# Turning x and five conditioning vectors by transposes, with x scaled by tokens first

## The edit

At stage ends x is scaled by the norm factor in the layout by tokens, into `yt` (the first column group by VectorE, the other three by ScalarE), and then turned by plain transposes; the diagonal goes. ScalarE does the scale and shift of pairs 1, 3 and 5. The five units are turned by eight transposes each into banks 6 and 7, and VectorE adds each turned tile up along its free axis; one unit at a time uses the banks.

```diff
+            def turn_columns(src):
+                for c in range(KC // 2):
+                    last = pe.transpose(ps[:, 6 + c // 4, c % 4 * P:(c % 4 + 1) * P], src[:, c * P:(c + 1) * P], ident)
+                last.then_inc(columns_done, 1)
             def unit_columns(un):
-                src, pick = ((acc[:, 0, :], ones[:, 0:2]), (acc[:, 1, :], ones[:, 0:2]), (mix_row[0], sel))[un]
-                for c in range(KC // 2):
-                    last = pe.matmul(ps[:, 2, 16 * un + 2 * c:16 * un + 2 * c + 2], src[:, c * P:(c + 1) * P],
-                                     pick, start=True, stop=True)
-                if un == 2:
-                    last.then_inc(columns_done, 1)
+                if un == 0:
+                    pe.wait_ge(mix_copied, 2)
+                else:
+                    pe.wait_ge(columns_read, un)
+                turn_columns((acc[:, 0, :], acc[:, 1, :], mix_row[0])[un])
...
             def sum_columns(un):
-                for c in range(KC // 2):
-                    last = pe.matmul(ps[:, 6, 2 * c:2 * c + 2], acc[:, un % 2, c * P:(c + 1) * P], ones[:, 0:2],
-                                     start=True, stop=True)
-                last.then_inc(columns_done, 1)
+                turn_columns(acc[:, un % 2, :])
...
                 def turn_half(b, a):
-                        last = pe.matmul(ps[:, turn_bank(slot, b), c * T + a * P:c * T + (a + 1) * P],
-                                         x[:, a, k * P:(k + 1) * P], diag[:, a, :], start=True, stop=True)
+                        last = pe.transpose(ps[:, turn_bank(slot, b), c * T + a * P:c * T + (a + 1) * P],
+                                            yt[:, a, k * P:(k + 1) * P], ident)
                 def turn(b):
                     if b % 2 == 0:
-                        pe.wait_ge(x_step, 8 * j + b + 2)
-                    if b >= 4:
-                        pe.wait_ge(u_shifted, 8 * (j + 1) + b - 3)
-                    turn_pair(x, 0, b, turn_bank(slot, b), u_t)
+                        pe.wait_ge(x_scaled, 6 * j + b)
+                    if b in (5, 7):
+                        pe.wait_ge(act_shifted, 3 * j + (b - 3) // 2)
+                    elif b >= 4:
+                        pe.wait_ge(u_shifted, shifts_through(j, b - 4))
+                    turn_half(b, 0)
+                    turn_half(b, 1)
                 def ahead(s):
                     if s == 0:
-                        for a in range(2):
-                            pe.wait_ge(diag_ready, 3 + 2 * j + a)
-                            pe.wait_ge(x_step, 8 * j + a + 1)
-                            turn_half(0, a)
-                            turn_half(1, a)
+                        pe.wait_ge(first_scaled, 3 * j + 1)
+                        turn_half(0, 0)
+                        turn_half(1, 0)
+                        for b in range(2):
+                            pe.wait_ge(first_scaled, 3 * j + 2 + b)
+                            turn_half(b, 1)
+                    elif s == 1:
                         turn(2)
+                        turn(3)
                     elif s < SL - 2:
                         turn(s + 2)
...
-            def boundary(j, w0):
-                hi(w0 + 2, 2)
-                hi(w0 + 3, 3)
-                for b in range(PAIRS):
-                    pair_high(8 * (j + 1) + b, mt[b % 2])
-                    if 2 <= b < 6:
-                        hi(w0 + 2 + b, (2 + b) % SLOTS)
+            def boundary(j, w0, shift):
+                def scale_x(g):
+                    for a in range(2):
+                        cols = slice(g * GW, (g + 1) * GW)
+                        act.wait_ge(rstd_ready, 4 + 4 * j + 2 * a)
+                        act.wait_ge(x_step, 8 * j + 2 * g + a + 1)
+                        act.activation(yt[:, a, cols], x[:, a, cols], ACT.Copy, scale=r_x[:, a:a + 1]
+                                       ).then_inc(x_scaled, 1)
...
+                high(0)
+                shifted(1)
+                high(1)
+                scale_x(1)
                 hi(w0 + 2, 2)
                 hi(w0 + 3, 3)
+                for b in (2, 4):
+                    high(b)
+                    shifted(b + 1)
+                    scale_x(b // 2 + 1)
+                    hi(w0 + b + 2, (b + 2) % SLOTS)
+                    high(b + 1)
+                    hi(w0 + b + 3, (b + 3) % SLOTS)
+                high(6)
+                high(7)
...
+            def finish_columns(n, un):
+                dve.wait_ge(columns_done, n + 1)
+                dve.wait_ge(mod_ready, un)
+                col = unit_col(un)
+                rows = ps[:, 6:8, :].rearrange("p b (c f) -> p (b c) f", f=P)
+                if un == 2:
+                    rows = rows[:, :, 0:P:32]
+                dve.tensor_reduce(t8[:, :], rows, AX_X, ALU.add).then_inc(columns_read, 1)
+                dve.wait_ge(columns_read, n + 1)
+                dve.tensor_tensor(vt[:, col:col + KC // 2], t8[:, :], bT[:, col:col + KC // 2],
+                                  ALU.add).then_inc(mod_ready, 1)
...
             for t in range(25):
...
                 for k in LATE_AT.get(t, ()):
                     late_unit_slab(k)
-            finish_first()
+                if t >= 22:
+                    finish_columns(t - 22, t - 22)
...
-                dve.tensor_scalar(diag[:, a, :], ident, r_x[:, col], None, ALU.mult).then_inc(diag_ready, 1)
+                dve.wait_ge(x_step, 8 * j + a + 1)
+                for first, wide in ((0, GW),) if a == 0 else ((0, T), (T, T)):
+                    dve.tensor_scalar(yt[:, a, first:first + wide], x[:, a, first:first + wide], r_x[:, col], None,
+                                      ALU.mult).then_inc(first_scaled, 1)
...
-                for a in range(2):
-                    x_piece(j, 1, a)
...
-                shifted(0)
-                for b in range(PAIRS):
-                    if b + 1 < PAIRS:
-                        shifted(b + 1)
-                    low(b)
-                    if b < 7:
-                        lo(w0 + 1 + b, (1 + b) % SLOTS)
-                    if b in (1, 3):
-                        for a in range(2):
-                            x_piece(j, b // 2 + 2, a)
+                for b in range(0, PAIRS, 2):
+                    shifted(b)
+                    if b < 6:
+                        x_piece(j, b // 2 + 1, 0)
+                    low(b)
+                    if b:
+                        lo(w0 + b, b % SLOTS)
+                    if b < 6:
+                        x_piece(j, b // 2 + 1, 1)
+                    else:
+                        shifted(7)
+                    low(b + 1)
+                    lo(w0 + b + 1, (b + 1) % SLOTS)
```

More of the change, by code:

```diff
@@ L52 @@
 LATE_UNIT, LATE_SLOTS = 4, 3
+ACT_PAIRS = (1, 3, 5)
 DVE_FIRST = 2
@@ L196, in backbone_program @@
         late_used = sem("late_used")
-        mix_used, mix_copied, first_row_ready, columns_done, gate_spread, gate_step = (sem(n) for n in (
-            "mix_used", "mix_copied", "first_row_ready", "columns_done", "gate_spread", "gate_step"))
+        mix_used, mix_copied, first_row_ready, columns_done, columns_read, gate_spread, gate_step = (sem(n) for n in (
+            "mix_used", "mix_copied", "first_row_ready", "columns_done", "columns_read", "gate_spread",
+            "gate_step"))
         hi_ready, lo_ready, slab_used, m_used = (sem(n) for n in ("hi_ready", "lo_ready", "slab_used", "m_used"))
@@ L212, in backbone_program @@
             "ysq_ready", "yg_ready", "zsq_ready", "xz_ready", "sums_ready", "n_step", "x_step"))
+        first_scaled, x_scaled, act_shifted = sem("first_scaled"), sem("x_scaled"), sem("act_shifted")
         rows_landed, gs_ready, u_shifted, u_hi, u_ready, n_sums = (sem(n) for n in (
@@ L260, in row_of, with shifts_through @@
             return ps[:, 4 * (pg % 2) + a, :]
+        def shifts_through(j, b):
+            return 8 + 5 * j + sum(1 for p in range(b + 1) if p not in ACT_PAIRS)
         def turn_bank(slot, b):
@@ L759, in _ @@
                 if t == 21:
-                    pe.wait_ge(pt_copied, 2 * HEADS)
                     pe.wait_ge(m_used, UNIT)
@@ L763, in _ @@
                     pe.wait_ge(m_used, DVE_FIRST * UNIT)
-                    pe.wait_ge(mix_copied, 1)
                 if t >= 21:
@@ L790, in out_waits @@
                     pe.wait_ge(first_row_ready, 1)
-                    pe.wait_ge(mix_copied, 2)
+                    pe.wait_ge(pt_copied, 2 * HEADS)
                     spread_gate(0, 2)
@@ L795, in out_waits @@
                 if s == SL // 2 + 1:
+                    pe.wait_ge(columns_read, 3)
                     pe.wait_ge(late_used, UNIT)
@@ L1129, in out_stage, with shifted, high @@
                             row_squares(j, pg0 + i, i)
-            def boundary(j, w0):
+            def boundary(j, w0, shift):
+                slot = (w0 // SL + 1) % 2
+                def shifted(b):
+                    act.wait_ge(u_t, 8 * j + b + 1)
```

(65 more changed lines are left out.)

## The program it belongs to

```python
def rmsnorm(t, gain):
    tf = t * lax.rsqrt(jnp.mean(t * t, axis=-1, keepdims=True) + NORM_EPS)
    return tf * gain
def modulate(t, gain, shift, scale):
    return rmsnorm(t, gain) * (1 + scale) + shift

for l in range(DEPTH):
    sh_m, sc_m, gt_m, sh_f, sc_f, gt_f = split(silu(c) @ w_mod[l] + b_mod[l], 6)
    ux = modulate(x, g[0], sh_m, sc_m)
    mix_x = attention_and_fourier(ux) if l == 0 else short_conv_mix(ux)
    x = x + gt_m * rmsnorm(mix_x, g[1])
    x = x + gt_f * rmsnorm(sq_relu_mlp(modulate(x, g[2], sh_f, sc_f)), g[3])
```

## Where the time went without the edit

| | |
|---|---|
| median of 3 runs | 2294.62 us (2293.51 to 2298.75) |
| profiled execution | 2290.86 us, span 2289.1 us |
| TensorE (PE) busy | 2213.6 us, 97% |
| VectorE (DVE) busy | 1660.9 us, 73% |
| ScalarE (ACT) busy | 1002.0 us, 44% |
| DMA, mean share over the 16 engines | 76.7% for the main queue |
| chain that ended last | PE 87%, DVE 5%, DMA 4%, issue 2%, ACT 1% |

### One profiled run, no edit

How to read it: one execution, slowest core, us unless ns; L and a number is a source line. 1 busy time by engine, 2 the same in 40 slices (tenths; PEclk the granted TensorE clock), 3 DMA queues, 4 the chain that set the end, 5 groups by cost and what they waited for, 6 DMA issues and landing times.

```text
span 2289.1 us, 31071 instructions
## 1 busy us (share of the span) xinstructions
PE 2213.6 (97%) x11423; PEld 1825.0 (80%) x11423; DVE 1660.9 (73%) x1799; ACT 1002.0 (44%) x1233; POOL 98.8 (4%) x32
## 2 busy tenths in 40 slices
PE   7899998899999999999989999999999999999998
PEld 3478567788888888888868888878888888888887
DVE  0266666798788888888989889988887554655565
ACT  3164543544344344344444444454444443443443
POOL 0000000001010110110101101100011000000000
PEclk9899999999999999999999999999999999999999
DMA  9966977688888878889867888895887666666654
GB/s 374 357 219 234 369 263 261 233 264 271 296 278 287 295 257 302 288 269 312 300 203 276 286 294 282 275 317 180 288 288 252 193 194 184 182 194 193 204 190 150
DMA packets 253898, 592.67 MB, mean 259 GB/s; under 512 B 18082, under 2 KB 18610, under 8 KB 253234
## 3 DMA queue, kind: packets, MB, share of 16 engines
q1 hardware_dynamic: 253746, 590.63, 76.7%
HBM read 588.46 MB, written 2.10 MB: 258 GB/s over the span
## 4 chain that ended last, share of the span: by engine, by line
PE 87%; DVE 5%; DMA 4%; issue 2%; ACT 1%; SPq 0%; DVEq 0%; ACTq 0%
PE ps L517 30%; PE ps L518 15%; PE ps L580 11%; PE ps L581 11%; PE ps L582 11%; PE ps L544 2%; DMA early<-in_w_mod_dram 2%; PE ps L475 1%; DMA raw<-in_mlp_w_dram 1%; DVE wlo L1208 1%; DVE acc L1218 1%; ACT whi L878 1%; DMA mraw<-in_w_mod_dram 1%; PE ps L672 1%; PE ps L703 0%
## 5 line engine op out<-in xcount | busy, mean ns | idle before, releaser
L1208 DVE TENSOR_TENSOR wlo<-raw,whi 128x1024 fp32r<-128x1024 f32 x712 | 901.9, 1271 | 435.8 <-ACT whi L878 434.3
L878 ACT ACTIVATE whi<-raw 128x1024 fp32r<-128x1024 f32 x712 | 751.4, 1058 | 962.5 <-PE ps L582 384.5
L517 PE MATMUL ps<-u,whi 128*128 128x512 f32 x2944 | 1037.7, 397 | 7.8 <-DVE wlo L1208 4.7
L518 PE MATMUL ps<-u,wlo 128*128 128x256 f32 x2944 | 824.5, 280 | 1.4 <-issue 1.4
L517 PEld LDWEIGHTS ps<-u,whi 128*128 128x128 f32 x2944 | 553.6, 188 | 144.9 <-issue 6.7
L518 PEld LDWEIGHTS ps<-u,wlo 128*128 128x128 f32 x2944 | 556.4, 189 | 1.9 <-issue 1.8
L580 PE MATMUL ps<-whi,h 128*128 128x512 f32 x1216 | 475.9, 391 | 5.0 <-DVE wlo L1208 4.9
L581 PE MATMUL ps<-wlo,h 128*128 128x512 f32 x1216 | 474.0, 390 | 0.0
L582 PE MATMUL ps<-whi,h 128*128 128x512 f32 x1216 | 473.8, 390 | 0.0
L1218 DVE SCALAR_TENSOR_TENSOR acc<-mraw,cs,acc 128x1024 f32<-128x1024 f32 x240 | 311.2, 1297 | 6.4 <-DMA mraw<-in_w_mod_dram 6.1
L580 PEld LDWEIGHTS ps<-whi,h 128*128 128x128 f32 x1216 | 228.9, 188 | 55.8 <-DVE wlo L1208 7.7
(11 more groups left out here) (191 smaller groups left out, 1266.1 us busy)
## 6 DMA issues: line engine op xcount, KB each, us to landing
raw<-in_mlp_w_dram SPq DMA_DIRECT2D x512, 512.0 KB, 4.6
mraw<-in_w_mod_dram SPq DMA_DIRECT2D x272, 512.0 KB, 5.6
early<-in_w_mod_dram SPq DMA_DIRECT2D x96, 512.0 KB, 6.6
raw<-in_conv_w_in_dram SPq DMA_DIRECT2D x96, 512.0 KB, 5.6
raw<-in_att_w_in_dram SPq DMA_DIRECT2D x40, 512.0 KB, 5.1
raw<-in_att_w_out_dram SPq DMA_DIRECT2D x32, 512.0 KB, 5.9
raw<-in_conv_w_out_dram SPq DMA_DIRECT2D x32, 512.0 KB, 6.1
raw<-in_w_mod_dram SPq DMA_DIRECT2D x16, 512.0 KB, 6.8
```

The costliest lines, as they stand in the source:

```text
L517: pe.matmul(bank, whi[:, s % SLOTS, cols], src[:, k, :], start=(k == 0), stop=False)
L518: last = pe.matmul(bank[:, 0:T], wlo[:, s % SLOTS, cols], src[:, k, 0:T], start=False, stop=(k == KC - 1))
L878: act.activation(whi[:, s, :], raw[:, s, :], ACT.Copy).then_inc(hi_ready, 1)
L1208: dve.tensor_tensor(wlo[:, s, :], raw[:, s, :], whi[:, s, :], ALU.subtract).then_inc(lo_ready, 1)
```

## Measured

The edit cost 0.97% of the run time.

The changed kernel took 2319.59 us (median of 4 runs, 2313.57 to 2324.7) against 2294.07 us before: ratio 1.0097, 95% interval 1.0076 to 1.0119. The two medians lie 25.5 us apart; by the ratio the change costs about 22 us.

The account below looks back on a forecast made before the run. The prediction took TensorE to bound the kernel nearly everywhere. From 2294.6 us it added 9 at the columns and took off 1 at the boundaries, giving 2302.6 us, range 2295.5 to 2308.

Parts of the forecast that it names:

- 9 us lost at the columns: End of attention: turns wait for VectorE's additions, gate spread starts near 365 instead of 354.78 us; plus 9 us.
- 1 us gained at the boundaries: Three stage ends: cheaper turns against waits for scaled x; minus 1 us in all, within 0 to minus 7.5.
- the chain keeps about the old pace: Boundaries: pairs 4 and 6 wait for ScalarE's scaling, yet pace about holds; 0 to 1 us gained per boundary.
- a sentence on an idle array: Columns: the gate spread no longer starts after an idle array, which takes 1 to 1.5 us off the 10 us.
- The rival in the prediction: TensorE alone holds the boundaries, giving 7.5 us; column stall costs 7; ends at 2294 us; chance within 0.2%: 0.22.

## Looking back

### Why the prediction was wrong

The forecast was 2302.6 us, 9 us lost at the columns and 1 us gained at the boundaries, within 2295.5 to 2308. The time was 2319.59 us. The direction was right; the place was not. The main cause is the boundaries, the three stage ends where x is turned: their part of the change alone made the kernel 18 us slower (ratio 1.0079), the part that turns the five conditioning vectors into columns 2.7 us (ratio 1.0012, an interval that includes no change).

The step that failed is the estimate that at the boundaries "the chain keeps about the old pace", gaining 0 to 1 us each. Each became 4.5 to 4.9 us longer (30.2 to about 35 us from the last norm factor to the next group's first eviction), 14.2 us in all, and behind the second another 3.3 us went, which the sum did not hold at all: there TensorE waits 2.52 us instead of 0.81 for a slab that VectorE subtracts. The prediction named the chain, that turns of pairs 4 and 6 wait for ScalarE's scaling and this for an x piece that VectorE makes behind a low-part subtraction, but it laid that chain beside the old pace as if the engines stayed busy. They do not: pair 2 of x's column tiles is now turned only after the first slab, VectorE idles 2.5 us for that turn, and only then adds the next piece of x; its second half comes behind a whole slab's subtraction. The turn of pair 4 then waits 1.95 us. With the same work and only the order changed, x added and scaled before pairs 2 and 4 are shifted, the boundaries' part took 2297.85 us against 2297.76 us before. So the loss in whole time is one of order on VectorE and ScalarE, shown to within 4 us, and not the price of scaling or of sharing the shifts.

The second miss is TensorE's clock. The prediction gave the columns a sentence on an idle array and the boundaries none. Before, 16 passes of turns kept TensorE busy from the norm factor until 0.6 us ahead of the first slab, and the granted clock was 1.0 when it began. After, four transposes stand there; TensorE idled 2.35 us, the granted clock stayed at 0.5 for the first 3.5 us of the slab, and the slab took 4.45 us instead of 2.9; after the 1.95 us wait a second slab ran slow. With the boundaries' part alone the slab took 4.67 us; ten more transposes in the idle stretch ahead of it brought it to 2.9 us and the kernel 7 us down (2307.59 from 2314.58 us, with intervals that overlap; 5.3 us in the traces' boundaries). This is the lesser of two causes: where x comes ahead, the same ten transposes changed the whole time by nothing that can be measured (ratio 0.9996 against 1.0005). The Trainium skill, TensorE: Matmul & The Clock Gate (Part 4: PE-mode transpose), says of one kernel that the full clock does not engage for transposes. Here it did: in the run with ten more, nothing but 14 transposes ran from 456.7 us, the granted clock rose from 0.50 to a mean of 0.74 in 459 to 461 us, and the first slab matmul at 460.15 us already kept full speed. By the page the slab would have stayed at 4.67 us and the ten transposes could have gained nothing; it took 2.9, and the measurement decides.

The columns: the mechanism, each turn waiting for VectorE's addition of the one before behind its late steps, was right and so was its size in place. The second turn was forecast at 347.7 us (349.68 measured, in an execution that was 1.7 us late ahead of it), the third at 360.6 (363.64), the gate spread near 365 (369.96, behind a slab that ran at the low clock). With the columns' part alone they came at 346.91, 359.29 and 364.88 us. The term was plus 9; from ahead of the columns to 400 us the traces show plus 11, and plus 8 with that part alone. But in whole time the columns' part alone cost only 2.7 us (at most 6.4); taking a delay in place for a cost of the whole kernel is a second size that the sum had wrong. Why so little of it arrives is open in the main. The sum left out that the two units turned later get cheaper too: at the upper clock eight transposes take 0.87 us, the sixteen passes before them 1.70. Moving VectorE's additions of the first two units ahead of the late steps took 9.7 us off that kernel (2288.66 from 2298.37 us), to 7 us below the one before; that shows the place of the additions as the columns' loss.

The rival in the prediction, that TensorE alone holds the boundaries and pays out 7.5 us, did not happen: the first slab did start 0.5 us sooner after the norm factor (4.0 us instead of 4.6), but that was lost at once to the low clock, and TensorE's share of the chain that ended last fell from 87% to 80%.

### What to carry to other kernels

When work moves to another engine to relieve the one that is busy, draw the new chain across engines with its idle stretches, item by item for two rounds of the loop; a busy share of each engine per round says nothing of a wait that passes through three in-order queues. Work that depends on nothing in the loop (here x's pieces and their scaling) goes ahead of the first thing that waits. Making TensorE's small work shorter in front of a large group of matmuls can cost more than it saves, if it is the work that brings the clock up: here 16 passes ahead of a slab became 4 transposes, because they got cheaper and a part moved behind it, and the slab took 1.55 us longer.

### What the runs showed of the hardware

Transposes of 128x128 f32 raised TensorE's granted clock here: with 14 of them from 456.7 to 459.9 us and nothing else, the slab behind them ran at the upper level (2.9 us; 4.67 us without ten of them). A transposed unit costs TensorE half the passes of the sum by ones (8 instead of 16), 0.87 us instead of 1.70 in the same stretch at full clock (335.51 to the next matmul at 336.38 us after, against 333.81 to 335.51 us before); at the lower level the eight took 1.59 us and the sixteen 3.41. Two runs of kernels that are the same in a stretch can differ in the clock there: a first slab of unchanged boundaries took 2.9 us three times in the kernel before, and 3.84, 4.50 and 2.90 us with the columns' part alone.
